# Scores of a dilated attention: two items of a head in one PSUM bank, computed in one step

### Which function is being tuned?

```python
def dilated_branch(q, k, v, window, dilation):      # (128, 1), (512, 4), (2048, 16)
    band = window // dilation
    ...
    s = jnp.einsum("brhnqd,brhnkd->brhnqk", qb, kk).astype(jnp.float32)
    ...
    s = jnp.where(mask, s, NEG_INF)
    m = jnp.max(s, axis=-1)
    p = jnp.exp(s - m[..., None])
    l = jnp.sum(p, axis=-1)
    o = jnp.einsum("brhnqk,brhnkd->brhnqd", p, vv.astype(jnp.float32)) / l[..., None]
    lse = m + jnp.log(l)
    ...

def dilated_attention_mixer(x, positions, k_sh, v_sh, w_q, w_o):
    ...
    for g, (window, dilation) in enumerate(BRANCHES):
        o, lse = dilated_branch(q[:, :, g], k_sh[:, :, g], v_sh[:, :, g], window, dilation)
        ...
    wts = jax.nn.softmax(jnp.stack(lses, axis=0), axis=0)
    o = jnp.einsum("gbsh,gbshd->bshd", wts, jnp.stack(outs, axis=0))
    return o.astype(x.dtype).reshape(B, S, N_HEADS * HEAD_DIM) @ w_o
```

### What was edited?

The scores of items 0 and 1, 2 and 3, 4 and 5, 6 and 7 are computed together at the step of the even one: the even item goes to columns 0 to 255 of the head's bank, the odd one to columns 256 to 511, and the odd item's step does nothing on TensorE. The step waits for the maxima of the item before the pair, and counts `at_scores` once for each head when both items are there. VectorE takes the items one by one as before, each from its half of the bank.

```diff
--- before.py
+++ after.py
@@ -448,9 +448,9 @@
         V0_BANKS = (bank[0], bank[1])
         V12_BANKS = (bank[4], bank[5], bank[6], bank[7])
 
-        def score_bank(group, it, a):
-
-            return bank[a]
+        def scores_of(it, a, lo):
+
+            return bank[a][:, 256 * (it % 2) + lo:256 * (it % 2) + 256]
 
 
         def piece(n):
@@ -732,7 +732,7 @@
                 elif n == 19:
                     mix_hi_block(6)
                 if n == 27:
-                    act.wait_ge(at_scores, 16 * KC)
+                    act.wait_ge(at_scores, 8 * KC)
                     round_unit(FFN_B)
                 fill = fill_of(n)
                 if fill and fill[0] == 0 and fill[2]:
@@ -1221,10 +1221,10 @@
                         dve.wait_ge(at_out, cnt(2, 1))
                     for a in range(2):
                         n = 2 * (it % 4) + a
-                        dve.wait_ge(at_scores, cnt(16, 2 * it + a + 1))
+                        dve.wait_ge(at_scores, cnt(8, 2 * (it // 2) + a + 1))
                         if it >= 6:
                             dve.wait_ge(at_trans, cnt(16, 2 * (it - 6) + a + 1))
-                        v.tensor_tensor_reduce(p_slot(it, a)[:, lo:256], score_bank(group, it, a)[:, lo:256],
+                        v.tensor_tensor_reduce(p_slot(it, a)[:, lo:256], scores_of(it, a, lo),
                                                mask_b[:, m0:m0 + 256 - lo], -1.0,
                                                -NEG if it < 4 else nm0r[:, n:n + 1], ALU.add, ALU.min,
                                                (nm0 if it < 4 else nm)[:, n:n + 1]).then_inc(at_negmax, 1)
@@ -1795,23 +1795,27 @@
 
                 if name[0] == "S":
 
-                    it = int(name[1])
-                    t = it % 4
-                    lo = P if it == 0 else 0
-                    depth = 1
-                    out = [score_bank(group, it, a) for a in range(2)]
+                    first = int(name[1])
+                    if first % 2:
+                        return
                     for a in range(2):
-                        if it >= depth:
-                            pe.wait_ge(at_negmax, cnt(16, 2 * (it - depth) + a + 1))
-                    parts = [(0, slice((t - 1) * P if t else 0, (t + 1) * P), slice(lo, 256))] if it < 4 else \
-                        [(br, slice(t * P, (t + 1) * P), slice((br - 1) * P, br * P)) for br in (1, 2)]
-                    for n, (br, keys, cols) in enumerate(parts):
+                        if first:
+                            pe.wait_ge(at_negmax, cnt(16, 2 * (first - 1) + a + 1))
+                    parts = []
+                    for it in (first, first + 1):
+                        t = it % 4
+                        keys = slice((t - 1) * P if t else 0, (t + 1) * P)
+                        if it < 4:
+                            parts.append((t, 0, keys, P if it == 0 else 0))
+                        else:
+                            parts += [(t, br, slice(t * P, (t + 1) * P), (br - 1) * P) for br in (1, 2)]
+                    for n, (t, br, keys, lo) in enumerate(parts):
                         for a in range(2):
                             rows_ = slice(HD * a, HD * a + HD)
-                            last = n == len(parts) - 1
-                            ins = mm(out[a][:, cols], qk[rows_, 4 * br + pair, t * P:(t + 1) * P],
+                            at = 256 * (t % 2) + lo
+                            ins = mm(bank[a][:, at:at + keys.stop - keys.start], qk[rows_, 4 * br + pair, t * P:(t + 1) * P],
                                      qk[rows_, 4 * br + 2 + pair, keys], start=True, stop=True)
-                            if last:
+                            if n == len(parts) - 1:
                                 ins.then_inc(at_scores, 1)
                 elif name[0] == "T":
                     it = int(name[1])
```

### What does the profiler show before the change?

One profiled execution on the slowest core, in us unless ns is written; L12 is line 12 of the kernel. 1 busy time (PEld: TensorE's weight loads), 2 busy tenths in 40 slices (PEclk: granted clock), 3 DMA queues, 4 the chain that ended last, 5 costly groups with the idle time before them and its releaser, 6 DMA issues.

```text
span 2128.5 us, 26014 instructions
## 1 busy us (share of the span) xinstructions
PE 2077.0 (98%) x10206; PEld 1721.4 (81%) x10206; DVE 1166.5 (55%) x1950; ACT 707.6 (33%) x1077; POOL 9.7 (0%) x23
## 2 busy tenths in 40 slices
PE   8999999999999999999998999999998899999998
PEld 6888888888788898888976888888887678888887
DVE  6647444422865757757657744442489756444323
ACT  4224322222523323333234422221334554222212
POOL 0000000000000000000000000000000000000000
PEclk9999999999999999999999999999999999999999
DMA  4862222222224151151411222232322121222221
GB/s 174 116 117 73 101 97 96 99 99 99 94 84 119 60 151 62 65 139 60 131 48 60 79 99 95 85 112 89 107 88 78 40 93 69 99 96 99 99 99 59
DMA packets 37193, 198.53 MB, mean 93 GB/s; under 512 B 3911, under 2 KB 7016, under 8 KB 15736
## 3 DMA queue, kind: packets, MB, share of 16 engines
q1 hardware_dynamic: 28192, 179.91, 24.2%
q10 hardware_dynamic: 7992, 14.80, 3.1%
q0 software_dynamic: 928, 2.70, 2.5%
HBM read 181.14 MB, written 3.67 MB: 87 GB/s over the span
## 4 chain that ended last, share of the span: by engine, by line
PE 91%; DVE 6%; ACT 2%; issue 1%; DMA 0%; ACTq 0%; DVEq 0%
PE bank L1561 78%; PE bank L1602 5%; PE bank L1850 3%; PE bank L1812 2%; PE bank L1828 1%; DVE c L1389 1%; DVE work L978 1%; PE bank L1591 1%; ACT w_hi L519 1%; DVE p L1227 0%; DVE w_lo L918 0%; DVE w_lo L920 0%; PE bank L1867 0%; DVE v1s L1198 0%; DVE work L985 0%
## 5 line engine op out<-in xcount | busy, mean ns | idle before, releaser
L1561 PE MATMUL bank<-x_hi,w_hi 128*128 128x512 f32 x1580 | 627.8, 397 | 2.8 <-ACT y L820 2.8
L1561 PE MATMUL bank<-x_hi,w_lo 128*128 128x512 f32 x1580 | 616.6, 390 | 0.0
L1561 PE MATMUL bank<-x_lo,w_hi 128*128 128x512 f32 x1580 | 615.8, 390 | 0.0
L918 DVE TENSOR_TENSOR w_lo<-w_raw,w_hi 128x2048 fp32r<-128x2048 f32 x131 | 299.4, 2290 | 423.7 <-ACT w_hi L519 423.7
L519 ACT ACTIVATE w_hi<-w_raw 128x2048 fp32r<-128x2048 f32 x131 | 249.5, 1907 | 338.0 <-PE bank L1561 321.2
L1561 PEld LDWEIGHTS bank<-x_hi,w_hi 128*128 128x128 f32 x1580 | 297.0, 188 | 72.7 <-issue 10.6
L1561 PEld LDWEIGHTS bank<-x_hi,w_lo 128*128 128x128 f32 x1580 | 297.0, 188 | 63.0
L1561 PEld LDWEIGHTS bank<-x_lo,w_hi 128*128 128x128 f32 x1580 | 297.2, 188 | 60.7 <-issue 1.4
L1561 PE MATMUL bank<-ff_hi,w_hi 128*128 (+2 forms) x542 | 208.1, 384 | 0.0
L1561 PE MATMUL bank<-ff_lo,w_hi 128*128 (+2 forms) x542 | 207.9, 384 | 0.0
L1561 PE MATMUL bank<-ff_hi,w_lo 128*128 (+2 forms) x542 | 207.9, 384 | 0.0
(11 more groups left out here) (215 smaller groups left out, 2277.2 us busy)
## 6 DMA issues: line engine op xcount, KB each, us to landing
w_raw<-w_all SPq DMA_DIRECT2D x167, 1024.0 KB, 4.9
qk<-qk_next ACTq DMA_DIRECT2D x32, 384.0 KB, 10.5
w_raw<-w_all SPq DMA_DIRECT2D x6, 256.0 KB, 9.3
h<-x_t ACTq DMA_DIRECT2D x3, 512.0 KB, 8.0
skew<-erow POOLq DMA_DIRECT2D x8, 192.0 KB, 8.7
out_t<-h SPq DMA_DIRECT2D x3, 512.0 KB, 2.9
bias<-skew POOLq DMA_DIRECT2D x8, 128.0 KB, 6.0
w_raw<-w_all SPq DMA_DIRECT2D x4, 128.0 KB, 3.5
```

The source lines that it names most:

```text
L918: ins = v.tensor_tensor(w_lo[p][:, part], raw, hi, ALU.subtract)
L1561: ins = mm(out, b if flip else a, a if flip else b, start=start and n == 0, stop=stop and n == 2, **kw)
```

### How long did it take before?

| | |
|---|---|
| time, median of 3 runs | 2129.84 us (2129.34 to 2129.95) |
| profiled execution: its time, its span | 2130.3 us, 2128.5 us |
| TensorE busy with matmuls | 2077.0 us (98%) |
| VectorE, ScalarE busy | 1166.5 us (55%), 707.6 us (33%) |
| chain that ended last | TensorE 91%, VectorE 6%, ScalarE 2% |
| score matmuls (L1812), start of the first and the last | 662.0 us, 1138.4 us |
| share of L1812 in that chain | 2% |

### Faster or slower?

Change in run time: -0.16%.

| | before | after |
|---|---|---|
| time, median | 2129.47 us (2126.46 to 2131.35, 20 runs) | 2125.49 us (2122.74 to 2128.76, 20 runs) |
| ratio to before | | 0.9984 (95%: 0.9977 to 0.9990) |
| profiled execution: time, span | 2130.3, 2128.5 us | 2125.14, 2123.3 us |
| TensorE busy | 2077.0 us | 2063.9 us |
| TensorE's waits from 655 to 1160 us, all rows with a releaser | 8.6 us | 16.5 us |

The medians lie 4.0 us apart, about a third of the 11.3 us that were forecast, and the ratio puts the gain at 0.16% (0.10% to 0.23%). TensorE's busy time fell by 13.1 us, so the work on it did shrink; but its waits in the attention grew by 7.9 us.

What follows compares the result with a forecast made beforehand. TensorE was taken to bound the kernel where the change acts: 2129.8 less 10.6 for insertions saved, less 2 for old waits, plus 1 for new waits, or 2118; predicted 2118.5 us, between 2112 and 2125.5.

Steps and rivals of the forecast that it cites:

- What bounds the kernel there: Where the change acts, between attention steps: TensorE bounds the kernel and hardly waits for the other engines.
- What a merged step saves: Score steps between weight products: each insertion saved is worth 0.83 less 0.50, 0.33 us.
- the insertion of one item: One item's score step between two weight products: 1.29 us pass instead of 0.46, so it costs 0.83 us.
- an allowance for each further matmul: Score matmuls of a full item: some 0.02 us for each of four, raising its columns' 0.42 us to 0.50.
- the 10.6 forecast: Attention on TensorE: 32 insertions saved, four in each of eight head pairs, give 10.6 us.
- the step that failed: TensorE's waits for maxima, 2.7 and 2.1 us before: 2 us of them go, about 1 us of new waits come.
- The argument that the later release costs nothing: Even item reaches VectorE some 0.5 us later, but products hiding its maximum and exponential come later by as much.
- The forecast of slower: Score matmuls carry the cost, nothing is saved, transposes wait: about 2136.7 us; slower by over 0.2% given 0.04.
- transposes wait: In the slower case, transposes of items 4 and 6 wait 0.43 us in each of eight pairs.

### Why the prediction missed: the saving was there, but a chain on other engines took most of it back

- **What bounds the kernel there.** The prediction took TensorE to be the bound of the whole attention and to wait hardly at all for the other engines. That failed for the first four of the eight items (blocks of scores) of each pair of heads. There the next thing TensorE needs is the permutation of the maxima of items 0 to 3, a small product on TensorE that the later items build on. In the first of a group's two pairs of heads it waits for a chain that begins with item 0's scores: maximum on VectorE, exponential and pieces of weights on ScalarE, rests of weights, maxima and copies of values on VectorE. In the first pair of the first group the chain took 11.27 us before and 11.29 us after. TensorE was only 0.49 us ahead of it before the change; such a small wait says that two engines are nearly level, not that one of them is free of the other.
- **What a merged step saves.** The prediction put it at 0.33 us, from 0.83 us for the insertion of one item and an allowance for each further matmul. It measured 0.40 us (1.72 us from product to product, less 0.46, against twice 0.83), so 32 of them are 12.8 us, more than the 10.6 forecast. The mechanism held; its size was too low. A second item added 0.43 us (1.26 less 0.83) where 0.50 had been put down: 0.42 for its columns and 0.08 as an allowance for four matmuls that no run shows.
- **What is given back, the step that failed.** The prediction expected existing waits for maxima to shrink by 2 us and about 1 us of new ones. TensorE's waits in the attention rose instead from 8.6 to 16.5 us, 7.8 us of it ahead of the permutation (3.7 to 11.5 us); those of the score steps for maxima fell by 0.9 us only. The sum of the two, 12.8 - 7.9 = 4.9 us, is near the 5.2 us between the two profiled spans and the 4.0 us between the medians, 2129.47 and 2125.49 us. It leaves out TensorE's clock, which fell twice behind waits in the attention in either profile, once in the same place (the second permutation of group 3) and once in another.
- **The main cause, shown.** The merged steps ahead of the permutation earn nothing and those behind it earn all. What TensorE saves ahead of the permutation comes back as a wait there, and the chain that it waits for starts later: in the first pair TensorE was ready for the permutation 10.60 us behind the first score in place of 11.48, the chain let it go at 12.44 us in place of 11.97, so the wait rose from 0.49 to 1.84 us. With only items 4 to 7 in pairs the kernel took 2122.70 us, 6.4 us less than before; with only items 0 to 3 in pairs it took 2135.11 us, 6.0 us more than before. With copies of values moved into an idle stretch of VectorE, nothing else changed, the whole change took 2121.25 us, and the wait ahead of the permutation fell from 1.84 to 0.36 us. With ScalarE rounding its pieces of weights ahead of item 0's exponentials, nothing else changed, it took 2122.92 us, and the wait fell to 1.21 us in the first pair of a group and to nothing in the second.
- **The same without the clock.** From the first permutation of group 1 to that of group 2 the granted clock was 1.00 in five of the profiles, and the stretch holds four merged steps ahead of a permutation and four behind one. Only the kernel with items 0 to 3 alone in pairs had its clock fall there.

| kernel | permutation in group 1, in group 2 | apart |
|---|---|---|
| before | 811.38, 948.75 us | 137.37 us |
| only items 4 to 7 in pairs | 810.69, 946.50 us | 135.81 us |
| all items in pairs (the change) | 813.01, 949.42 us | 136.41 us |
| the change, weights ahead of the exponentials | 810.76, 945.98 us | 135.22 us |
| the change, copies of values earlier | 808.68, 943.64 us | 134.96 us |

The four merged steps behind a permutation save 1.56 us, 0.39 us each; the four ahead of one then cost 0.60 us. With the chain shortened the whole takes 0.59 us (weights) and 0.85 us (copies) less than with items 4 to 7 alone in pairs. How much of that a shorter chain would give without merged steps, from the 0.5 us that TensorE already waited there, was not run.

- **The argument that the later release costs nothing.** The prediction said that the products hiding item 0's maximum come later by as much. It didn't hold ahead of the permutation, where TensorE isn't what comes last. At the start of a pair the chain starts when both items are done, 1.10 us behind the first score in place of 0.64, and it is as long as ever, so the permutation moved back from 11.97 to 12.44 us behind the first score while TensorE was ready earlier. The changed kernel counts the scores of both items of a bank at once, so they are released together. The Trainium skill, page "PSUM — Partial Sum Buffer", section "PSUM bank collisions raise a hardware error", says that two engines may not be on one bank in the same partitions at the same time, whatever the columns. No run here shows that, and an earlier release of item 0, from a bank of its own, was not tried.
- **The forecast of slower.** It asked that nothing be saved by a merged step and that transposes wait; neither came. But a loss was closer than the chance of 0.04 said: with only items 0 to 3 in pairs the kernel was 6.0 us slower than before, by another way. The time, 2125.49 us, came out inside the range of 2112 to 2125.5 us by 0.01 us, which is luck, and 7 us above the forecast of 2118.5 us; a gain within 0.2%, as the measured 0.16% is, had been given a chance of 0.10.

What stays open is how much of the time of the changed kernel is due to the clock that falls behind the long wait of the first pair. In groups 0 to 2 of its profile that happened once (20.23 us from the permutation to that of the factors, against 18.78 and 18.80 us in groups 1 and 2, so 1.4 us). Over its 20 runs the time goes with the mean granted clock: six runs at 0.993 took 2122.74 to 2124.33 us, seven at 0.990 took 2126.89 to 2128.76 us. The saving does not rest on it, as four runs of the kernel before at 0.993 took 2126.45 to 2128.73 us. Why the clock falls behind one wait and not behind the next of the same length, no run shows.

### What carries over to other kernels?

A saving on the busiest engine is worth its full size only up to the next point where that engine needs a result of the others; work out for each such point what chain ends there, where it starts and how far the engine is ahead now. A wait of half a microsecond in the profile before, as the 0.49 us here, is the warning that the slack is used up. When two pieces are put in one step, ask which consumer started from the first piece, since it now starts after the second.

### What did the runs show of the hardware?

- A wait can cost more than its length. Behind waits of 1.8 us ahead of the permutation, in the first pairs of groups 0 to 2, the granted clock fell to a mean of 0.72 over the next 6 us in four of six places (three of three with only items 0 to 3 in pairs, one of three in the changed kernel). In these stretches it was at its lower level, 0.50 or 1.2 GHz, for a time, products followed each other by 0.43 us in place of 0.23, and about 1.5 us went each time. Over the same places the clock stayed at 1.00 in the kernel before, with waits of about 0.5 us, and with the weights ahead of the exponentials, with waits of 1.21 us. In group 3 the kernel before shows such falls too, behind waits of 1.65 us (1080.0 to 1083.0 us, clock 0.53) and 2.10 us (1125.0 to 1129.0 us, 0.50).
- A block of score matmuls on 64 rows costs some 0.40 us beside its columns at the two sizes measured: 0.83 us for four matmuls, 1.26 us for eight. Part of it is at its front edge. The scores start 0.32 us behind the last product (667.52 to 667.84 in the changed kernel) and 0.53 us behind a block of four transposes (683.84 to 684.37). On the full 128 rows, transposes start 0.24 us behind a product (678.50 to 678.74 with only items 4 to 7 in pairs), and a product 0.35 us behind four transposes (680.43 to 680.78 in the changed kernel). The back edge hardly differs: behind the block the second product comes 0.34 us after the first (668.90 to 669.24), and behind transposes 0.32 us (680.78 to 681.10). The Trainium skill, page "TensorEngine Tiling (Array Packing)", section "Key Properties", says that "Changing tiling mode (not just tile) drains the TensorE"; the 0.08 to 0.18 us more at the front edge agree with that. What makes up the rest of the 0.40 us is not shown.
